# Moving the samples' moba queries into the compression stage, the page scores beside the projections, and a conditioning pass into the key scores

## The chip, the cores and the metric

The kernel runs on one core of a Trainium2 chip, in one launch. The metric is the device time of that launch in microseconds (us). TensorE does the matrix products, VectorE and ScalarE the rest of the arithmetic, GpSimd (POOL) and SyncE (SP) issue most of the DMAs. Every engine works through its own instructions in order; semaphores tie them together.

## The reference, cut to what matters

Two layers of a transformer are computed for a prompt of 256 tokens and for 8 samples that decode one token each over a past of 1024 tokens, all in float32. The first layer is attention, the second a state-space mixer (S5); each is followed by an MLP. Four times an adaptive norm takes a row `c` through a 1024 x 3072 matrix to shift, scale and gate ("conditioning passes" 0 to 3; pass 1 belongs to the first MLP, pass 2 to the S5 layer).

```python
shift, scale, gate = adaln(c, ada_w, ada_b)         # one conditioning pass
h = modulate(x, norm_g, shift, scale)
mq, mk, mv, nq, kc, vc, ks, vs, kw, vw, gt = attn_project(h, w_in, qk_g)   # 2840 columns
o_moba = moba_attention(mq, past_mk, past_mv, ...)  # 8 heads; pages chosen by their mean score
o_cmp, o_sel = nsa_cmp_sel(nq, kc, vc, ks, vs, ...) # 32-token blocks through a small MLP; chosen blocks
o_win = window_attend(nq, kw, vw, ...)
x = x + gate * (concat(o_moba, gt * (o_cmp, o_sel, o_win)) @ w_out)
```

For the samples, `mk`, `mv`, `kc`, `vc`, `ks`, `vs` of the past lie in paged caches (64 pages of 128 tokens), and `kw`, `vw` in a window state, all read from HBM.

## The kernel before

The program is written by hand for each engine; the order of an engine's code is the order of its work. On TensorE, until the output projection, it is:

1. Conditioning pass 0, with the transposes of the first cache units beside it.
2. The compression of the samples' `kc`, `vc` pages: 32 cache units are transposed and multiplied in two halves of 64 instructions each (L813; float32 products are two instructions each).
3. The projections: six panels of `w_in` of up to 512 columns. For each panel the samples' rows come first (eight products in four column groups, L843), then the prompt's two tiles of 128 tokens (L849), and between them the sum of the samples' partial rows (L855). Two sets of three PSUM banks alternate. After panel 1 the samples' moba queries (`MQ`) are normed on VectorE and spread over all partitions, one sample at a time (`spread_q`, L827), and ScalarE copies them to `qb`. From panel 1 on, one panel of conditioning pass 1 (`ada(1, ...)`, L724) follows each.
4. The page scores of moba run on VectorE: for each sample and pair of pages a product of the page's keys with the query (L2114) and a sum (L2118). Its end is the semaphore `moba_scored`.
5. TensorE waits for `moba_scored`, sums the scores (`gate_sum`, L876), does the prompt's compression (L896); VectorE chooses pages and does the softmax (`soft(0, ...)`).
6. The moba values, 8 rounds of 8 units of 256 KB (`moba_pv`, L946). Between rounds 0 to 2, two panels each of conditioning pass 2 (`ada(2, ...)`). After round 3 the second compression layer (L961), then the prompt's moba heads in pairs (`pair_scores`, `pair_turn`, `pair_values`) among rounds 4 to 7. The pairs wait for `kc_copied`, VectorE's copy of the compressed keys.
7. The NSA key scores: 24 units (16 of selected keys, 8 of window keys): `turn_keys(n)` transposes a unit, ScalarE copies it, `score_keys(n - 1)` multiplies; `beside_keys(n)` holds small work. VectorE's second group of head norms of the prompt (`NQ`, `KSEL`, `KWIN`; L2309) lies beside it.
8. Selected values, the prompt's NSA heads in pairs, window values; then `w_out` at L1230.

Loads. SP issues the cache units into a ring `kv` of 8 slots, in the order of their use: compression units, moba keys, moba values, selected keys, window keys, selected values, window values. Each waits for `kv_free` of its slot, which TensorE or VectorE raises when the unit before it is used up. From value round 3 on POOL issues the odd units of the values and of the selected keys (`odd_values`, `odd_keys`). POOL also issues the weight panels (2 MB each) into a ring of four slots; `room(seq)` waits until the panel four earlier is used up (`mm_done`). The panel numbers are fixed: `w_in` 8, 9, 11, 13, 15, 17; pass 1 10, 12, 14, 16, 18, 19; the prompt's compression 20, 21; pass 2 22 to 27; `w_out` 30, 31.

Of the kernel before, what the change touches and what calls it, by code (L numbers as in the profile page):

```python
# [19 lines left out]
P = 128  # L20
# [41 lines left out]
W_OUT_START = 28  # L62
MLP_START = 30
# [170 lines left out]
def program(nc, I, O):  # L234
    scratch = nc.dram_tensor("toeplitz_rows", [16, 384], F32).ap()
    with ExitStack() as ctx:
# [51 lines left out]

        onehot = arena[0:33, 0:OH_ALL]
# [231 lines left out]
        def _(pool):  # L521
# [139 lines left out]
        def _(pe):  # L661
# [44 lines left out]
            def ada(n, mm_banks, dst, between=lambda i: None, first=0, end=6):  # L706
                row, lag = (late_row if n == 1 else ada_row), (2 if n in (0, 2) else 1)
# [79 lines left out]

            pe.wait_ge(N.bias_ev, 1)
# [9 lines left out]
            for half in range(2):  # L798
# [24 lines left out]
            def spread_q(col, banks):  # L823
                for b in range(TS):
                    if b >= 2:
                        pe.wait_ge(N.q_bc_ev, b - 1)
                    mm(banks[b % 2][:, 0:512], ident[0:TS, b:b + 1].to_broadcast([TS, P]), zs[:, col:col + 512],  # L827
                       start=True, stop=True).then_inc(N.q_bc, 1)


# [3 lines left out]
            pe.wait_ge(N.padded_ready, 1)  # L834
            for p in range(6):
                seq = W_IN_SEQ[p]
                w = min(512, IN_COLS - 512 * p)
                pe.wait_ge(ring_full[seq % SLOTS], panel_full(seq))
                samples = bank[3 * (p % 2) + 2]
                if p >= 2:  # L840
                    pe.wait_ge(N.z_ev, 3 * (p - 2) + 2)
                for k in range(KC):
                    last = mm(samples[group(k), 0:w], hs32[:, k, :], ring[:, seq % SLOTS, w * k:w * k + w], start=(k < 4), stop=(k >= 4))  # L843
                last.then_inc(N.zs_mm, 1)
                for t in range(2):
                    if p >= 2:
                        pe.wait_ge(N.z_ev, 3 * (p - 2) + 2 * t + 1)
                    for k in range(KC):
                        last = mm(bank[3 * (p % 2) + t][:, 0:w], hT[:, k, P * t:P * t + P],  # L849
                                  ring[:, seq % SLOTS, w * k:w * k + w], start=(k == 0), stop=(k == KC - 1))  # L850
                    last.then_inc(N.mm_done, 3 if t else 1)
                    if t == 0:

                        pe.wait_ge(N.zs_rows, p + 1)
                        mm(samples[0:TS, 0:w], cst[:, C_SL:C_SL + TS], zs_part[:, p % 2, 0:w], start=True, stop=True).then_inc(N.zs_sum, 1)  # L855
# [18 lines left out]

            pe.wait_ge(N.moba_scored, 1)
            mm(bank[0][:, 0:512], ones[:], s_raw, start=True, stop=True).then_inc(N.gate_sum, 1)  # L876
# [27 lines left out]
            own_m, own_s, own_w = own[:, 0:64], own[:, 64:128], own[:, 128:192]  # L904

            def sums_max(br, last_dim, mine):

                pe.wait_ge(N.mx_in, br + 1)
                out = max_of(br)
                last = tr(out[0:64, 0:P], last_dim)  # L910
                if mine is not None:
                    last = tr(out[0:64, P:P + 8], mine, 8)
                last.then_inc(N.mx_tr, 1)

            def sums_spread(br):
                pe.wait_ge(N.mx_diag, br + 1)
                mm(spread_of(br), ones[0:64, :], diag, start=True, stop=True).then_inc(N.mx_bc, 1)

            def sums(br, mine):
                pe.wait_ge(N.p_ready, br + 1)  # L920
                l = l_of(br)
                for half in range(2):
                    for par in range(2):
                        rows, cols = slice(64 * half + 32 * par, 64 * half + 32 * par + 32), slice(32 * half, 32 * half + 32)
                        last = mm(l[rows, :], (s_cs if br == 1 else lsum)[:, cols], ones[:, 0:1], start=True, stop=mine is None)
                        if mine is not None:
                            last = mm(l[rows, :], mine[:, cols], ones[0:8, 0:1], start=False, stop=True)
                last.then_inc(N.l_done, 1)

            sums_max(0, m1, own_m)  # L930
            sums_spread(0)
# [40 lines left out]
            pe.wait_ge(N.ada_row, 6 * 3)  # L972
# [1755 lines left out]
```

## Time and profile before

| | us |
|---|---|
| median of 3 runs | 1153.68 |
| lowest and highest run | 1152.95, 1155.2 |
| the profiled execution's own time | 1160.17 |
| its span, from first to last instruction | 1158.5 |
| mean granted clock of TensorE, share of full speed | 0.909 |

| engine | busy us | share of the span |
|---|---|---|
| TensorE products | 1018.8 | 88% |
| TensorE weight loads | 748.5 | 65% |
| VectorE | 432.8 | 37% |
| ScalarE | 264.4 | 23% |
| POOL | 137.3 | 12% |

The shares are means over stages with different limits: what a change in one stage is worth is read from that stage. All times below are microseconds from the span's start. Line numbers (L...) are those of the kernel before. In a timeline a row holds the start, the length, the engine, the line, the operation, the tiles and the count of one or of several merged instructions; idling just ahead of it and what ended it stand in brackets.

### The profile page before, as it was taken

The numbers are of one execution on the slowest core, as the hardware profiler recorded it, in microseconds if no ns is written. First come the engines' busy times: TensorE is split into PE (matmuls) and PEld (weight loads), VectorE is DVE, ScalarE is ACT, GpSimd is POOL, SyncE is SP. The second block draws the span as 40 slices with busy tenths as digits, with TensorE's granted clock in tenths as the row PEclk, the third lists the DMA queues.
The fourth block names the chain that finished last, engine by engine and source line by source line (L and its number), as shares of the span: only waits on it lengthen the run. The fifth ranks groups of instructions, "written<-read, shape, count | busy, mean of one in ns | idle before, by whom it ended". The sixth has DMA issues, their size and how long they took to land.

```text
span 1158.5 us, 20171 instructions
## 1 busy us (share of the span) xinstructions
PE 1018.8 (88%) x7924; PEld 748.5 (65%) x7924; DVE 432.8 (37%) x958; ACT 264.4 (23%) x570; POOL 137.3 (12%) x180
## 2 busy tenths in 40 slices
PE   4868999984688877799989999996779999999998
PEld 2646633342144554487878888875568888878886
DVE  0354027887423537315996200028912220000000
ACT  2253122111024425214123432013111221100001
POOL 1010000011024210000110111111112111101110
PEclk9779998995798757799999999996789999999999
DMA  9993537998977583306734443453474444444441
GB/s 319 325 300 111 191 133 251 392 344 306 402 261 241 148 315 119 96 1 156 269 112 145 145 135 120 145 174 112 135 210 120 139 145 145 146 144 144 146 145 37
DMA packets 105578, 215.08 MB, mean 186 GB/s; under 512 B 20560, under 2 KB 53136, under 8 KB 105401
## 3 DMA queue, kind: packets, MB, share of 16 engines
q0 software_dynamic: 40160, 153.20, 39.1%
q1 hardware_dynamic: 63434, 57.81, 15.9%
q10 hardware_dynamic: 1904, 2.94, 0.7%
q8 instruction: 58, 0.95, 0.3%
q14 instruction: 22, 0.18, 0.0%
HBM read 210.63 MB, written 7.48 MB: 188 GB/s over the span
## 4 chain that ended last, share of the span: by engine, by line
PE 66%; DVE 13%; DMA 8%; SPq 6%; issue 5%; ACT 2%; DVEq 0%; POOL 0%; ACTq 0%; POOLq 0%
PE psum L1283 20%; PE psum L1274 14%; PE psum L1499 5%; DMA sb_arena<-in_cache_moba_kv 5%; PE psum L665 3%; PE psum L813 3%; SPq L394 3%; PE psum L1230 3%; PE psum L1244 3%; DVE sb_sq L2114 3%; DVE sb_sq L2118 3%; SPq L445 3%; PE psum L849 2%; PE psum L724 2%; DMA sb_arena<-in_cache_nsa_kv 1%
## 5 line engine op out<-in xcount | busy, mean ns | idle before, releaser
L1283 PE MATMUL psum<-sb_arena,sb_ring 128*128 128x264 f32 x1024 | 230.8, 389 | 2.5 <-DVE sb_arena L2367 2.3
L1283 PEld LDWEIGHTS psum<-sb_arena,sb_ring 128*128 128x128 f32 x1024 | 195.8, 191 | 36.4 <-issue 3.1
L1274 PE MATMUL psum<-sb_hT,sb_ring 128*128 128x264 f32 x896 | 200.2, 386 | 0.0
L1274 PEld LDWEIGHTS psum<-sb_hT,sb_ring 128*128 128x128 f32 x896 | 170.2, 190 | 28.6
L665 PE MATMUL psum<-sb_cst,sb_arena 128*128 128x128 f32 (+3 forms) x451 | 81.6, 322 | 36.2 <-DVE sb_arena L2147 9.0
L665 PEld LDWEIGHTS psum<-sb_cst,sb_arena 128*128 128x128 f32 (+3 forms) x451 | 57.7, 162 | 55.6 <-issue 28.3
L2374 DVE SCALAR_TENSOR_TENSOR sb_xT<-psum,sb_mods,sb_xT 128x256 f32<-128x256 f32 (+1 forms) x16 | 7.7, 484 | 224.4 <-PE psum L1283 224.4
L849 PE MATMUL psum<-sb_ring,sb_hT 128*128 128x512 f32 (+1 forms) x192 | 79.4, 567 | 0.0
L849 PEld LDWEIGHTS psum<-sb_ring,sb_hT 128*128 128x128 f32 x192 | 35.6, 190 | 44.1 <-issue 39.8
L2367 DVE TENSOR_TENSOR sb_arena<-sb_arena x16 | 19.7, 1257 | 109.6 <-ACT sb_arena L1803 51.9
L601 POOL DMA_DIRECT2D sb_ring<-in_mlp_w x28 | 24.7, 883 | 300.3 <-issue 145.8
L1499 PE MATMUL psum<-sb_sq,sb_ring 128*128 128x264 f32 x256 | 58.1, 386 | 0.0
L1499 PEld LDWEIGHTS psum<-sb_sq,sb_ring 128*128 128x128 f32 x256 | 48.7, 190 | 8.1
L608 POOL DMA_DIRECT2D sb_ring<-in_mlp_w x32 | 28.3, 883 | 212.1 <-PE psum L1283 147.6
L724 PE MATMUL psum<-sb_ring,sb_cT 128*32 128x512 f32 x288 | 43.0, 704 | 11.7 <-DMA sb_ring<-in_attn_ada_w 10.5
L2114 DVE TENSOR_TENSOR sb_sq<-sb_arena 128x512 f32<-128x512 f32 x64 | 41.9, 689 | 11.2 <-ACT sb_arena L1628 5.2
L946 PE MATMUL psum<-sb_arena 128*32 128x512 f32 x128 | 37.3, 701 | 6.5 <-DMA sb_arena<-in_cache_moba_kv 6.4
L2118 DVE TENSOR_REDUCE sb_sq<-sb_sq 128x1024 f32 x32 | 39.0, 1220 | 4.8 <-DVE sb_sq L2114 1.3
L2030 DVE COPY sb_arena<-psum 64x256 f32<-64x256 f32 x64 | 27.3, 426 | 33.7 <-PE psum L665 32.6
L1783 ACT COPY sb_arena<-psum 32x2048 f32<-32x2048 f32 x16 | 29.7, 1857 | 30.8 <-PE psum L665 30.5
L813 PE MATMUL psum<-sb_arena,sb_ring 128*128 128x256 f32 x128 | 32.1, 417 | 1.0 <-ACT sb_arena L1585 1.0
L1230 PE MATMUL psum<-sb_hT,sb_ring 128*128 128x264 f32 x128 | 32.4, 412 | 0.3 <-issue 0.3
(446 smaller groups left out, 1162.7 us busy)
## 6 DMA issues: line engine op xcount, KB each, us to landing
sb_ring<-in_mlp_w POOLq DMA_DIRECT2D x64, 1024.0 KB, 6.4
sb_arena<-in_cache_moba_kv SPq DMA_DIRECT2D x108, 256.0 KB, 6.7
sb_ring<-in_attn_ada_w POOLq DMA_DIRECT2D x6, 2048.0 KB, 20.8
sb_ring<-in_mlp_ada_w POOLq DMA_DIRECT2D x6, 2048.0 KB, 10.4
sb_ring<-in_ssm_ada_w POOLq DMA_DIRECT2D x6, 2048.0 KB, 17.4
sb_ring<-in_mlp_ada_w POOLq DMA_DIRECT2D x12, 1024.0 KB, 6.7
sb_ring<-in_attn_w_in POOLq DMA_DIRECT2D x5, 2048.0 KB, 11.5
sb_arena<-in_cache_nsa_kv SPq DMA_DIRECT2D x64, 128.0 KB, 2.8
```

The costliest lines, as they stand in the source:

```text
L394: _, values = nc.values_load_multi_w_load_instructions(pt[0:1, DS(first, n)], [engine], min_val=0, max_val=POOL - 1)
L665: return nc.tensor.transpose(out, in_, ident[0:rows, 0:rows])
L724: last = mm(mm_banks[i % len(mm_banks)][group(k), 0:512], cT[:, k, :], ring[:, seq % SLOTS, 512 * k:512 * k + 512], start=(k < 4), stop=(k ...
L813: last = mm(bank[kind][:, 0:256], w1k[kind][:, i, :], at(pairs[:, 4096 * kind + P * i:], (2048, 2), (1, P)), start=(i == 0), stop=(i == CM ...
L849: last = mm(bank[3 * (p % 2) + t][:, 0:w], hT[:, k, P * t:P * t + P], ring[:, seq % SLOTS, w * k:w * k + w], start=(k == 0), stop=(k == KC ...
L946: mm(bank[5][rows, 0:512], p_of(half, r // 2, pg), kv[:, seq % KVS, :], start=(r == 0 and pg < 2), stop=(r == 7 and pg == 7)).then_inc(kv_ ...
L1230: last = mm(bank[ch][:, 0:T], ring[:, seq % SLOTS, 512 * k + P * ch:512 * k + P * ch + P], hT[:, k, :], start=(k == 0), stop=(k == KC - 1))
L1274: last = mm(bank[m % 4][:, 0:T], panels[:, j, 256 * k + P * ch:256 * k + P * ch + P], hT[:, k, :], start=(k == 0), stop=(k == KC - 1))
L1283: last = mm(bank[2 * pair + c][:, 0:T], panels[:, j, 256 * f + P * c:256 * f + P * c + P], actT[:, 8 * j + f, :], start=(j == 0 and f == 0 ...
L1499: last = mm(bank[b][:, 0:T], panels[:, seq % SLOTS, 256 * k + P * zi:256 * k + P * zi + P], yT[:, k, :], start=(k == 0), stop=(k == KC - 1))
L2114: tt(prod[:, 512 * (pg % 2):512 * (pg % 2) + 512], kv[:, pg, :], qb[:, DS(b, 1), :].rearrange("p b c -> p (b c)"), ALU.mult).then_inc(kv_f ...
L2118: last = red(sraw_b[:, DS(b, 1), 8 * (pg - 1):8 * (pg + 1)].rearrange("p b c -> p (b c)"), prod.rearrange("p (h d) -> p h d", d=64), AX, A ...
```

## The change

- The samples' products with `w_in` panel 0 move into half 0 of the compression (bank 6), the sum of their rows too; ScalarE copies the queries to a buffer `zq`, VectorE norms them there. The eight spreads move into half 1 of the compression, one behind every second product of its first kind.
- The projections use one set of three banks (0, 1, 2) in place of two.
- VectorE scores the pages ahead of the samples' own moba keys; the root of those keys' norms stands on ScalarE behind panel 4. `gate_sum` stands on TensorE behind panel 4 (bank 3), the maximum (`moba_max`) and its spread (`moba_spread`) beside the last two panels of pass 1.
- Pass 2 moves from the moba values into the key scores, ahead of units 10, 13, 15, 18, 21 and 23 (bank 7, turned into bank 5). POOL loads its first four panels behind the moba values, the fifth behind odd key unit 9, the sixth behind unit 13; POOL's wait for `moba_scored` is gone. Its sums (`mods_evac(2)`) move to just ahead of `w_out`'s outputs.
- The second group of head norms moves from the key scores to just ahead of the moba pairs.

```diff
+ADA2_AT = (10, 13, 15, 18, 21, 23)
...
+        zq = pbuf[0:TS, 1024:1536]
...
             pool.wait_ge(N.c_loaded, 64)
-            pool.wait_ge(N.moba_scored, 1)
-            load_ada(SEQ["ada2"], I["ssm_ada_w"][0])
             for r in range(3, TS):
                 odd_values(r)
-            for u in range(1, 16, 2):
+
+            def load_ada2(first, end):
+                load_ada(SEQ["ada2"], I["ssm_ada_w"][0], first, end)
+
+            load_ada2(0, 4)
+            for u in (1, 3, 5, 7, 9):
                 odd_keys(u)
+            load_ada2(4, 5)
+            for u in (11, 13):
+                odd_keys(u)
+            load_ada2(5, 6)
+            odd_keys(15)
...
+            def spread_q(b, banks):
+                if b == 0:
+                    pe.wait_ge(N.zs_normed, 1)
+                if b >= 2:
+                    pe.wait_ge(N.q_bc_ev, b - 1)
+                mm(banks[b % 2][:, 0:512], ident[0:TS, b:b + 1].to_broadcast([TS, P]), zq, start=True, stop=True).then_inc(N.q_bc, 1)
...
+            def sample_rows(p, samples):
+                seq, w = W_IN_SEQ[p], panel_width(p)
+                for k in range(KC):
+                    last = mm(samples[group(k), 0:w], hs32[:, k, :], ring[:, seq % SLOTS, w * k:w * k + w], start=(k < 4), stop=(k >= 4))
+                last.then_inc(N.zs_mm, 1)
+
+            def sample_sum(p, samples):
+                w = panel_width(p)
+                pe.wait_ge(N.zs_rows, p + 1)
+                mm(samples[0:TS, 0:w], cst[:, C_SL:C_SL + TS], zs_part[:, p % 2, 0:w], start=True, stop=True).then_inc(N.zs_sum, 1)
...
+                        if half == 0 and kind == 0 and i == 8:
+                            pe.wait_ge(N.padded_ready, 1)
+                            pe.wait_ge(ring_full[W_IN_SEQ[0] % SLOTS], panel_full(W_IN_SEQ[0]))
+                            sample_rows(0, bank[6])
+                        if half == 0 and kind == 1 and i == 2:
+                            sample_sum(0, bank[6])
+                        if half and kind == 0 and i % 2:
+                            spread_q(i // 2, bank[6:8])
...
+                    if p >= 2:
+                        pe.wait_ge(N.z_ev, 3 * (p - 1) + 2)
+                    sample_rows(p, bank[2])
...
-                if p == 1:
-
-                    pe.wait_ge(N.zs_normed, 1)
-                    spread_q(MQ, bank[6:8])
-                    pe.wait_ge(N.q_bc_ev, 8)
+                if p == 4:
+                    pe.wait_ge(N.moba_scored, 1)
+                    mm(bank[3][:, 0:512], ones[:], s_raw, start=True, stop=True).then_inc(N.gate_sum, 1)
+                if p == 5:
+                    pe.wait_ge(N.z_ev, 17)
+                    moba_max()
                 if p:
                     ada(1, bank[6:7], bank[7], first=p - 1, end=p)
+            moba_spread()
             ada(1, bank[6:7], bank[7], first=5)
...
-            for r in range(3):
+            for r in range(4):
                 moba_pv(r)
-                ada(2, bank[2:4], bank[6], first=2 * r, end=2 * r + 2)
-            moba_pv(3)
...
+                if n in ADA2_AT:
+                    i = ADA2_AT.index(n)
+                    if i:
+                        pe.wait_ge(N.osum_ready, 2)
+                    ada(2, bank[7:8], bank[5][:, 256:], first=i, end=i + 1)
...
-                if p == 0:
-                    act.wait_ge(N.head_sums, 1)
-                    f(sss[:, 0:8], sss[:, 0:8], ACT.Sqrt).then_inc(N.head_roots, 1)
-                elif p == 1:
+                if p == 4:
                     act.wait_ge(N.head_sums, 2)
                     f(sss[:, 8:16], sss[:, 8:16], ACT.Sqrt).then_inc(N.head_roots, 1)
-                    spread_evac(bank[6:8])
...
+            head_norms(zf, ss, GROUPS[1:], sqf, 2, 5)
+            scaled(z_heads, ss, GROUPS[1:], GAINS[2:], 2).then_inc(N.z_normed, 1)
+            dve.wait_ge(N.z_normed, 2)
             dve.wait_ge(N.cmp2_mm, 1)
             cp(kvp, bank[4][0:8, 64:320])
             cp(kvc, bank[7][:, 0:512]).then_inc(N.kc_copied, 1)
-
-            mods_evac(2)
...
             dve.wait_ge(N.osum_ready, 2)
-            head_norms(zf, ss, GROUPS[1:], sqf, 2, 6)
-            then(scaled(z_heads, ss, GROUPS[1:], GAINS[2:], 2))
-            dve.sem_inc(N.z_normed, 1)
...
+            mods_evac(2)
             shift_columns(1)
```

## Rows read from the trace of the kernel before

**Rows 1.** The page: the chain that ended last, by line, share of the span.
```profile
PE psum L1283 20%; PE psum L1274 14%; PE psum L1499 5%; DMA sb_arena<-in_cache_moba_kv 5%; PE psum L665 3%; PE psum L813 3%; SPq L394 3%; PE psum L1230 3%; PE psum L1244 3%; DVE sb_sq L2114 3%; DVE sb_sq L2118 3%; SPq L445 3%; PE psum L849 2%; PE psum L724 2%; DMA sb_arena<-in_cache_nsa_kv 1%
```

**Rows 2.** Timeline of TensorE, 110 to 200 us: start, length, instruction, count [idle before].
```profile
117.84 15.64 PE L813 MATMUL psum<-sb_arena,sb_ring 128*128 128x256 f32 x64 [1.01 <-ACT sb_arena L1585]
...
134.56 1.93 PE L843 MATMUL psum<-sb_ring,sb_arena 128*32 128x512 f32 x16 [1.08 <-issue]
...
136.41 7.13 PE L849 MATMUL psum<-sb_ring,sb_hT 128*128 128x512 f32 x16
...
143.48 1.03 PE L855 MATMUL psum<-sb_arena,sb_cst 128*8 128x512 f32 x2
...
168.44 10.58 PE L827 MATMUL psum<-sb_arena,sb_cst 8*128 8x512 f32 x16
...
179.69 3.29 PE L724 MATMUL psum<-sb_ring,sb_cT 128*32 128x512 f32 x16 [0.68 <-ACT sb_arena L1628]
```

**Rows 3.** Timeline of TensorE, 199 to 500 us.
```profile
237.73 1.92 PE L724 MATMUL psum<-sb_ring,sb_cT 128*32 128x512 f32 x16
...
255.09 1.16 PE L870 MATMUL psum<-sb_cst,sb_arena 128*64 128x64 f32 x32
...
274.13 3.65 PE L896 MATMUL psum<-sb_ring,sb_arena 128*32 128x128 f32 x64
...
334.89 0.50 PE L989 MATMUL psum<-sb_arena 64*128 64x128 f32 x4 [0.67 <-ACT sb_arena L1664]
...
370.82 1.09 PE L665 MATMUL psum<-sb_cst,sb_arena 128*128 128x128 f32 x4
...
396.79 0.66 PE L665 MATMUL psum<-sb_cst,sb_arena 128*128 128x128 f32 x4
```

**Rows 4.** Timeline of VectorE, 95 to 300 us.
```profile
169.26 0.19 DVE L2060 RECIPROCAL sb_arena<-sb_arena 8x8 f32<-8x8 f32 x1 [5.59 <-ACT sb_arena L1647]
...
180.17 1.29 DVE L2114 TENSOR_TENSOR sb_sq<-sb_arena 128x512 f32<-128x512 f32 x2 [5.17 <-ACT sb_arena L1628]
...
271.98 0.10 DVE L2123 COPY sb_arena<-sb_sq 128x1 f32<-128x1 f32 x1
...
280.87 0.29 DVE L2149 TENSOR_REDUCE sb_arena<-psum 64x1 f32<-64x136 f32 x1 [0.52 <-PE psum L665]
...
283.96 1.07 DVE L2163 TENSOR_REDUCE sb_arena<-sb_arena 128x32 f32<-128x256 f32 x2 [0.93 <-ACT sb_arena L1671]
```

**Rows 5.** Busy time by stretch: PE, PEld, DVE, ACT, POOL, then PEclk, DMA, GB/s.
```profile
200.00:240.00 40.00, 40.00 (x248) 15.60 (x244) 35.73 (x43) 6.52 (x12) 4.44 (x6) 1.00 0.98 363
```

**Rows 6.** Timeline of VectorE, 296 to 440 us.
```profile
331.91 0.41 DVE L2191 COPY sb_arena<-psum 8x256 f32<-8x256 f32 x1 [27.68 <-PE psum L966]
...
392.61 1.10 DVE L2052 TENSOR_TENSOR sb_sq<-sb_arena 128x512 f32<-128x512 f32 x3
...
400.00 1.90 DVE L2070 TENSOR_TENSOR sb_arena<-sb_arena 128x1024 f32<-128x1024 f32 x3
```

**Rows 7.** Timeline of SP's queue, 255 to 480 us.
```profile
400.58 71.23 SPq L445 DMA_DIRECT2D sb_arena<-in_cache_nsa_kv  x64
```

**Rows 8.** Timeline of ScalarE, 180 to 500 us.
```profile
183.06 0.59 ACT L1579 COPY sb_arena<-psum 128x512 f32<-128x512 f32 x1 [3.42 <-PE psum L724]
...
278.24 1.28 ACT L1658 ACT_TABLE_LOAD   x1
```

**Rows 9.** Timeline of POOL, 0 to 560 us.
```profile
355.00 1.16 POOL L570 DMA_DIRECT2D sb_arena<-in_cache_moba_kv  x2 [0.64 <-PE psum L946]
...
409.40 1.78 POOL L533 DMA_DIRECT2D sb_ring<-in_attn_w_out  x2 [16.66 <-PE psum L1085]
...
411.18 3.51 POOL L596 DMA_DIRECT2D sb_ring<-in_mlp_w  x4
```

**Rows 10.** Landing of the last two w1 panels, issued at 412.9 and 413.8 (line 596).
```profile
DMA to landing us min/median/max: 24.0/25.2/26.3
```

**Rows 11.** Landing of the pass-1 panel that is issued at 151.87 (line 533).
```profile
DMA to landing us min/median/max: 8.5/8.5/8.5
```

More of the change, by code:

```diff
@@ L820, in _, with sums_max, sums_spread, sums @@
                     last.then_inc(N.cmp_mm, 1)
[L823 to L828, printed above, removed]
+            own_m, own_s, own_w = own[:, 0:64], own[:, 64:128], own[:, 128:192]
+            def sums_max(br, last_dim, mine):
+                pe.wait_ge(N.mx_in, br + 1)
+                out = max_of(br)
+                last = tr(out[0:64, 0:P], last_dim)
+                if mine is not None:
+                    last = tr(out[0:64, P:P + 8], mine, 8)
+                last.then_inc(N.mx_tr, 1)
+            def sums_spread(br):
+                pe.wait_ge(N.mx_diag, br + 1)
+                mm(spread_of(br), ones[0:64, :], diag, start=True, stop=True).then_inc(N.mx_bc, 1)
+            def sums(br, mine):
+                pe.wait_ge(N.p_ready, br + 1)
+                l = l_of(br)
+                for half in range(2):
+                    for par in range(2):
+                        rows, cols = slice(64 * half + 32 * par, 64 * half + 32 * par + 32), slice(32 * half, 32 * half + 32)
+                        last = mm(l[rows, :], (s_cs if br == 1 else lsum)[:, cols], ones[:, 0:1], start=True, stop=mine is None)
+                        if mine is not None:
+                            last = mm(l[rows, :], mine[:, cols], ones[0:8, 0:1], start=False, stop=True)
+                last.then_inc(N.l_done, 1)
+            def moba_max():
+                sums_max(0, m1, own_m)
+            def moba_spread():
+                sums_spread(0)
             normed(0)
@@ L834, in _ @@
             pe.wait_ge(N.padded_ready, 1)
+            pe.wait_ge(N.q_bc_ev, 8)
             for p in range(6):
-                seq = W_IN_SEQ[p]
-                w = min(512, IN_COLS - 512 * p)
+                seq, w = W_IN_SEQ[p], panel_width(p)
                 pe.wait_ge(ring_full[seq % SLOTS], panel_full(seq))
[L839 to L843, printed above, removed]
@@ L903, in _ @@
             last.then_inc(N.pb_mm, 1)
[L904 to L931, printed above, removed]
             sums(0, own_m)
@@ L1611, in _, with spread_evac @@
             nc.scalar.copy(pbias, bank[5][:, 0:2]).then_inc(N.pb_ev, 1)
+            act.wait_ge(N.tz_stored, 16)
+            act.wait_ge(N.zs_mm, 1)
+            nc.scalar.copy(zs_part[:, 0, :], bank[6][:, 0:512]).then_inc(N.zs_rows, 1)
+            act.wait_ge(N.zs_sum, 1)
+            nc.scalar.copy(zq, bank[6][0:TS, 0:512]).then_inc(N.z_ev, 1)
+            act.wait_ge(N.head_sums, 1)
+            f(sss[:, 0:8], sss[:, 0:8], ACT.Sqrt).then_inc(N.head_roots, 1)
+            def spread_evac(banks):
+                for b in range(TS):
+                    act.wait_ge(N.q_bc, b + 1)
+                    nc.scalar.copy(qb[:, b, :], banks[b % 2][:, 0:512]).then_inc(N.q_bc_ev, 1)
             for half in range(2):
@@ L1746, in evac_keys, with ada2_evac @@
                     nc.scalar.copy(keysT[:, n % 2, :], bank[2 + n % 2][:, 0:512]).then_inc(N.keys_ev, 1)
+            def ada2_evac(i):
+                ada_evac(2, bank[7:8], first=i, end=i + 1)
             evac_keys(0, 2)
-            act.wait_ge(N.head_sums, 5)
+            act.wait_ge(N.head_sums, 6)
             f(ssc[:, 0:4], ssc[:, 0:4], ACT.Sqrt)
@@ L2123, in _ @@
             cp(m1[:, 0:1], s_raw[:, 0:1]).then_inc(N.moba_scored, 1)
+            dve.wait_ge(N.z_ev, 5)
+            head_norms(zsf, sss, ((MK, 8, 8),), pbuf[0:8], 1, 2)
+            then(scaled(zs_heads, sss, ((MK, 8, 8),), ((MK, 8, 1),), 1))
+            then(tt(pbuf[0:8, 0:512], zq, zs[:, MK:MK + 512], ALU.mult))
+            then(red(sss[:, 0:8], pbuf[0:8, 0:512].rearrange("p (h d) -> p h d", d=64), AX, ALU.add))
+            then(stt(out=sss[:, 0:8], in0=sss[:, 0:8], scalar=SCALE, in1=biasO[:, 0:8], op0=ALU.mult, op1=ALU.add))
+            then(own_logits(0, 0))
+            then(nc.vector.memset(pbuf[:, 0:2048], 0.0))
             def logits(dst, raw, tiles, first_page, heads):
@@ L2131, in _ @@
             dve.wait_ge(N.gate_sum, 1)
-            then(red(g4, at(bank[0], (16, 32), (1, 8), (8, 2)), AX, ALU.add))
+            then(red(g4, at(bank[3], (16, 32), (1, 8), (8, 2)), AX, ALU.add))
             then(red(m1, at(g4, (32, 8), (1, 8), (8, 4)), AX, ALU.min))
```

96 lines of the change are left out of this document (46 added, 50 removed).

## The prediction, made before the change ran

> **What bounds the kernel now.** I read the chain that ended last first: by line the long TensorE stages after 490 us dominate it, but it also holds the page loads of the moba keys and values, VectorE's page scores (L2114, L2118) and instructions of SP's own queue (L394, L445) [rows 1]. All of the change lies ahead of 490 us, so I then went through the timelines of that part engine by engine. Four stretches matter.
>
> Projections, 134 to 256 us: TensorE is busy throughout. In the middle it spreads the samples' moba queries (10.58 us) and stands 0.68 us before the first panel of pass 1, which then takes 3.29 us where a later one takes 1.92 [rows 2, 3]. VectorE cannot score a page before these queries exist: it idles up to 180.17 and scores until 272.0 [rows 4]. TensorE, done at 256.2, waits for it. From 200 to 240 TensorE is busy for all 40 us, VectorE for 35.7, and the DMA engines are at 0.98 with 363 GB/s [rows 5]. So the scores are bound by their late start, and a little by DMA.
>
> Moba values, 286 to 332: pass 2's six panels and the values share DMA. VectorE has nothing to do for 27.7 us before 331.9 [rows 6].
>
> Key scores, 368 to 416: small TensorE work; a unit takes 1.73 us on average (370.82 to 396.79 for fifteen) [rows 3].
>
> Selected values: SP issues their 64 loads in one stretch from 400.58 for 71.2 us [rows 7]; it starts when the key units give up their buffers, and TensorE's pairs wait for it at its end. What delays key unit 16 therefore delays all that follows, one to one.
>
> **Part by part, on the times of the profiled execution.**
>
> *Queries in the compression.* Half 0 gains eight sample products (1.93) and their sum (1.03): 3.0 us [rows 2]. Half 1 gains eight spreads of two 512-column passes; sixteen such passes take 7.1 [rows 2]. ScalarE copies one out (0.59 [rows 8]) while TensorE does the next two compression products, so no wait is added. VectorE's norms of these queries lie beside half 0's remaining products; their price, if that cover is gone, is about 4 us. The projections then start at 134.6 + 10.1 = 144.7. They lose 3.0 for panel 0's samples, 10.6 for the spread, 0.7 of idling, and 1.4 of the slow panel: 15.7. The fourth pass-1 panel, at 237.73 before, comes 5.6 earlier, at 232.1. One output bank in place of two costs nothing: each copy (0.6) is hidden under the next eight sample products and the other tile's 7.1.
>
> *Scores beside the projections.* The last query copy lies at 117.8 + 3.0 + 7.8 (half the 15.6 of half 1) + 7.1 + 0.6 = 136.3. At the old pace (91.8 us) the scores end at 228, before TensorE asks for them at 232.1. Bounds: 223 without any waits for pages; 237 if DMA decides: about 33.6 MB (nine weight panels, 56 key units) from 144.7 on at 363 GB/s takes 93 us.
>
> *The chain behind them.* VectorE next needs the second root, which now stands in ScalarE's queue behind panel 4's copies: 232.1 + 0.6 + a table load of 1.28 [rows 8] + 0.2 = 234.2. Queued behind that root on ScalarE are the copies that TensorE's next panels wait for; they lose nothing as long as the scores are in by 232. The samples' own keys take 5.7 (from 169.26 to 175.0, where the idling before 180.17 begins), and gate and maximum took 8.9 with the gate sum inside, which now precedes them [rows 4]; so the maximum is there at 246 to 249. TensorE meets it with two panels to go, and I charge 2 us of waiting. Otherwise its 18.5 us from 237.73 to 256.2 are unchanged, and gate sum and maximum parts add 2: 254.6, then the prompt's compression (3.65) to 259 with its copies [rows 3]. ScalarE needs 5.5 for two table loads, gelu, and exp up to VectorE's sums (1.07): 264.3, where the old time is 285.0 [rows 4, 8].
>
> *Second group of head norms.* It moves out of the key stage (392.6 to 401.9: 9.3 us) to just ahead of the moba pairs. Its old cover was TensorE's key work; its new one would be the 27.7 us of idling, but with pass 2 gone that idling closes. VectorE then runs 19.2 (285.0 to 304.2) + 9.3 + 1.0 of copies without a gap: 264.3 + 29.5 = 293.8 [rows 4, 6]. Values: three more rounds of 2.1 MB at 363 GB/s and SP's issue, which I put at 7 each, then 1.9 for the last and 2.5 for the second compression layer: 266 + 21 + 4.4 = 291. VectorE ends last. The first pair scores come at 293.9 in place of 334.9: **41 us gained**; 36 with the late scores, 43 if TensorE never waits.
>
> *Pass 2 in the key scores.* The six panel loads no longer wait for the page scores; they move behind 20 value loads in POOL's queue and between its odd key units. POOL now issues four panels as soon as its last value loads are out (355.0 + 1.16), ahead of the odd key units in the same queue. No row shows a unit behind panels; the nearest is two w_out and four w1 panels, the same 8.4 MB: issued from 409.4, landing in the order of issue, the last issued at 413.8 and landing 26.3 us later, at 440.1 [rows 9, 10]. So 30.7 us, and unit 1 lands at about 387.5 in old times; TensorE wanted it at 370.8. Of these 16.7 I charge 15, because VectorE's work falls into the hold (bounds 0, not held, and 18). Units 11 and 15 now wait for POOL, which must first see panels 0 and 1 used up, and their data stand behind a fresh panel: 8.5 alone [rows 11] + 0.7 for the unit's 0.26 MB at 363 GB/s = 9.2. Unit 11 comes directly after panel 0: 9.2 less one unit's work, +7.5. Between panel 1 and unit 15 lie two units and panel 2: +3.2 (bounds for both together: half of it and 13). Panels 0 to 2 on TensorE: 2.5 each between 1.92 and 3.29 [rows 2, 3]: +7.5. Slow units after the hold: +2 (0 to 5). Sum **+35** at unit 16, so also at SP's 400.58; low bound 14 (unit 1 not held, half of the two refills, one slow unit), high 44. Panels 3 to 5 delay the end of the keys a little more, but the pairs behind it wait for SP's loads, not for the keys. Pass 2's two final VectorE operations move to just ahead of w_out's first output and lie beside its first products: nothing; uncovered, under 1 us.
>
> From w_out on nothing changes. Sum: −41 + 35 = −6. The profiled execution took 1160.2, 6.5 above the median of the runs; the sum makes it 1154.2, and against the median 1153.7 − 6.0 = **1147.7 us**.
>
> **Rivals.**
> *The small loads are not held by the panels.* Then unit 1 is in time and units 11 and 15 wait only for POOL's own issue; the give-back is 14, net −27: 1127. The Trainium skill's "DMA: Bandwidth & Descriptors", section "Queues, rings and completion order", says that completion is not in order for one issuing engine, which would allow this, and also that each ring's descriptors are taken up in order. By these landings the second part decides, and I give the rival little.
> *TensorE is slow through the whole key stage (the other side).* Four transposes took 1.09 at unit 1 and 0.66 at unit 16 [rows 3]. Each hold leaves TensorE idle; if it takes up work slowly after each, units 10 to 16 cost 0.65 more each (4.6 instead of the 2 charged), three panels 3.3 with slow turns (+3), and the moba pairs, which now start after VectorE's 29.5 us, begin slowly too (+3): −6 + 8.6 is net +2.6, 1156.3. It decides once unit 16 is over 41 later against the moba pairs than before. For it: key units ran slowly for most of the old stage too. Against: SP's loads of the pairs hide part.
> *The scores are bound by DMA.* They end at 237, the gain is 36, net −1: 1152.7. For it: 0.98 at 363 GB/s; against it: with the same two streams from 200 to 240 VectorE was still busy for 35.7 of 40.
>
> **Chances.** Forecast (net −13 to +1, own range 1141 to 1155) 0.60; loads not held 0.13; slow key stage 0.22; DMA-bound scores 0.05. 0.2% is 2.3 us, about what a measurement of this kernel can tell from no change. Faster: 0.43 of the forecast and the unheld loads, 0.56. Same: 0.15 and 0.03, 0.18. Slower: 0.02, 0.22 and 0.02, 0.26. The range goes from part of the unheld case to past the slow one: 1135 to 1158.
>
> **What would show it.** First page score at about 136, last at 228; no long TensorE gap before the prompt's compression; first pair scores near 294; VectorE without a long gap before them. Key unit 1 waiting for a POOL load some 15 us, unit 11 about 7, unit 15 about 3. SP's selected loads starting near 394. Wrong if unit 1 doesn't wait, if the pairs start after 300, or if those loads start before 385 or after 400.

## The result, and the profile after

The changed kernel takes 1179.49 us (median of 4 runs, 1176.24 to 1185.9) where the kernel before takes 1154.44 (4 runs, 1152.95 to 1157.68): 1.0225 times as long, 95% interval [1.0173, 1.0278]. The forecast was 1147.7, with a range to 1158. The profiled execution of the changed kernel took 1176.24, its span is 1174.5, 16.0 longer than before's. That is less than the 25 between the medians because before's profiled execution was above its median and this one is the fastest of its four; what makes the other three up to 10 us longer isn't shown by any trace here.

The places of the prediction, in the timeline of TensorE, first from the compression's second half (half 1) on:

```profile
118.31 1.10 PE L845 MATMUL psum<-sb_arena,sb_ring 128*128 128x256 f32 x4 [1.01 <-ACT sb_arena L1617]
119.34 1.12 PE L804 MATMUL psum<-sb_arena,sb_cst 8*128 8x512 f32 x2
...
122.50 1.95 PE L845 MATMUL psum<-sb_arena,sb_ring 128*128 128x256 f32 x4
124.38 2.07 PE L804 MATMUL psum<-sb_arena,sb_cst 8*128 8x512 f32 x2
...
146.41 8.92 PE L845 MATMUL psum<-sb_arena,sb_ring 128*128 128x256 f32 x32
156.41 13.97 PE L911 MATMUL psum<-sb_ring,sb_hT 128*128 128x512 f32 x32 [1.08 <-issue]
...
243.83 1.02 PE L918 MATMUL psum<-sb_sq,sb_ones 128*128 128x512 f32 x2
...
308.78 0.50 PE L1017 MATMUL psum<-sb_arena 64*128 64x128 f32 x4 [0.68 <-ACT sb_arena L1700]
```

L845 is a compression product (L813 before), L804 a spread. Four products and a spread took 1.1 each at first; from 122.5 on each of the two takes nearly twice that, with no idling in brackets. Half 1 lasts from 118.31 to 155.33, 37.0 us, where it was 15.64 [rows 2]; the projections start at 156.41 in place of 134.56. The gate sum at 243.83 (L918) shows that TensorE did not wait for the page scores; the pair scores start at 308.78 in place of 334.89 [rows 3]. Busy time and granted clock (PEclk, a share of 2.4 GHz) in the three parts of half 1 (columns as in [rows 5]):

```profile
118.30:122.50 4.20, 4.19 (x12) 1.92 (x13) 0.00 (x0) 0.59 (x1) 0.00 (x0) 1.00 0.72 246
122.50:146.40 23.90, 23.90 (x37) 9.93 (x36) 0.00 (x0) 3.52 (x6) 0.00 (x0) 0.50 0.12 45
146.40:155.30 8.90, 8.90 (x33) 7.23 (x32) 7.21 (x9) 0.59 (x1) 0.00 (x0) 0.80 0.43 133
```

While spreads alternate with products, TensorE is busy in all 23.9 us, and yet has 0.50 of its clock, 1.2 GHz. The clock comes back among the 32 products that have no spreads between them.

VectorE, the first score, the end of the scores and the wait ahead of the pairs:

```profile
147.56 1.29 DVE L2153 TENSOR_TENSOR sb_sq<-sb_arena 128x512 f32<-128x512 f32 x2 [29.36 <-ACT sb_arena L1655]
...
239.50 0.10 DVE L2162 COPY sb_arena<-sb_sq 128x1 f32<-128x1 f32 x1
...
305.80 0.41 DVE L2242 COPY sb_arena<-psum 8x256 f32<-8x256 f32 x1 [3.78 <-PE psum L995]
```

The scores run from 147.56 to 239.5 (180.17 to 272.0 before [rows 4]): 91.9 us, their old pace. The 27.68 of idling ahead of the pairs [rows 6] are down to 3.78.

The key stage, TensorE: unit 0, then each unit that waits, and unit 16:

```profile
343.67 1.09 PE L675 MATMUL psum<-sb_cst,sb_arena 128*128 128x128 f32 x4 [1.82 <-DMA sb_arena<-in_cache_nsa_kv]
...
362.58 1.12 PE L675 MATMUL psum<-sb_cst,sb_arena 128*128 128x128 f32 x4 [16.32 <-DMA sb_arena<-in_cache_nsa_kv]
...
394.01 1.11 PE L675 MATMUL psum<-sb_cst,sb_arena 128*128 128x128 f32 x4 [8.69 <-DMA sb_arena<-in_cache_nsa_kv]
...
397.09 2.91 PE L734 MATMUL psum<-sb_ring,sb_cT 128*32 128x512 f32 x16
...
411.28 1.12 PE L675 MATMUL psum<-sb_cst,sb_arena 128*128 128x128 f32 x4 [7.07 <-DMA sb_arena<-in_cache_nsa_kv]
...
412.88 1.12 PE L675 MATMUL psum<-sb_cst,sb_arena 128*128 128x128 f32 x4
```

Unit 0 comes 24.7 earlier than before (368.35), unit 16 16.1 later (396.79 [rows 3]). Between them, units 1, 11 and 15 wait 16.32, 8.69 and 7.07. SP's selected loads follow unit 16, as they did [rows 7], and POOL's queue shows what stands ahead of the waiting units (panels at L535, odd key units at L578):

```profile
416.69 71.78 SPq L447 DMA_DIRECT2D sb_arena<-in_cache_nsa_kv  x64
```

```profile
329.98 3.53 POOL L535 DMA_DIRECT2D sb_ring<-in_ssm_ada_w  x4
333.51 2.15 POOL L578 DMA_DIRECT2D sb_arena<-in_cache_nsa_kv  x4
...
400.34 0.90 POOL L535 DMA_DIRECT2D sb_ring<-in_ssm_ada_w  x1 [7.06 <-PE psum L734]
402.24 2.32 POOL L578 DMA_DIRECT2D sb_arena<-in_cache_nsa_kv  x4 [1.00 <-issue]
```

The DMAs issued from 333 to 336 (median us to landing, last column): the last panel, odd unit 1 on POOL's queue, and three pieces of an even unit on SP's.

```profile
sb_ring<-in_ssm_ada_w POOLq DMA_DIRECT2D x1, 2048.0 KB, 29.0
sb_arena<-in_cache_nsa_kv POOLq DMA_DIRECT2D x4, 64.0 KB, 27.4
sb_arena<-in_cache_nsa_kv SPq DMA_DIRECT2D x3, 64.0 KB, 10.4
```

64 KB behind the panels in the same queue take 27.4 us; the same 64 KB on SP's queue, beside the same panels, take 10.4. In the kernel before, with no panels about (issued from 359 to 363), both took 2.3. The chain that ended last, by line, has changed as this says:

```profile
PE psum L1315 19%; PE psum L1306 13%; PE psum L911 6%; PE psum L1531 5%; DMA sb_arena<-in_cache_nsa_kv 4%; PE psum L845 3%; SPq L396 3%; PE psum L1262 3%; SPq L447 3%; PE psum L675 2%; PE psum L734 2%; DMA sb_arena<-in_cache_moba_kv 2%; SPq L507 1%; PE psum L1276 1%; DMA sb_ring<-in_attn_ada_w 1%
```

VectorE's page scores (3% in each of two lines [rows 1]) are gone from it; the loads of the NSA units hold 4% in place of 1%.

### The profile page after: what moved, and what is told of

Read it like the earlier page. It is cut to its first block, busy times and chain, and to the rows that moved or that the text cites. A ratio compares the mean times of both kernels' runs of the same rounds, so it can differ in the third digit from the quotient of the medians.

```text
span 1174.5 us, 20166 instructions
## 1 busy us (share of the span) xinstructions
PE 1018.7 (87%) x7924; PEld 740.1 (63%) x7924; DVE 432.6 (37%) x958; ACT 262.6 (22%) x568; POOL 137.4 (12%) x180
## 4 chain that ended last, share of the span: by engine, by line
PE 66%; DMA 9%; SPq 8%; issue 7%; DVE 7%; ACT 2%; POOL 1%; POOLq 0%; DVEq 0%; ACTq 0%
PE psum L1315 19%; PE psum L1306 13%; PE psum L911 6%; PE psum L1531 5%; DMA sb_arena<-in_cache_nsa_kv 4%; PE psum L845 3%; SPq L396 3%; PE psum L1262 3%; SPq L447 3%; PE psum L675 2%; PE psum L734 2%; DMA sb_arena<-in_cache_moba_kv 2%; SPq L507 1%; PE psum L1276 1%; DMA sb_ring<-in_attn_ada_w 1%
## 5 line engine op out<-in xcount | busy, mean ns | idle before, releaser
L1315 PEld LDWEIGHTS psum<-sb_arena,sb_ring 128*128 128x128 f32 x1024 | 194.2, 190 | 36.3 <-issue 3.1
L1306 PE MATMUL psum<-sb_hT,sb_ring 128*128 128x264 f32 x896 | 201.7, 388 | 0.6 <-DMA sb_ring<-in_mlp_w 0.6
L675 PE MATMUL psum<-sb_cst,sb_arena 128*128 128x128 f32 (+3 forms) x451 | 77.8, 311 | 66.0 <-DMA sb_arena<-in_cache_nsa_kv 42.8
L675 PEld LDWEIGHTS psum<-sb_cst,sb_arena 128*128 128x128 f32 (+3 forms) x451 | 55.1, 156 | 85.1 <-DMA sb_arena<-in_cache_nsa_kv 43.3
L611 POOL DMA_DIRECT2D sb_ring<-in_mlp_w x28 | 24.7, 883 | 301.8 <-PE psum L1276 140.2
L2153 DVE TENSOR_TENSOR sb_sq<-sb_arena 128x512 f32<-128x512 f32 x64 | 41.9, 689 | 35.4 <-ACT sb_arena L1655 29.4
L1531 PEld LDWEIGHTS psum<-sb_sq,sb_ring 128*128 128x128 f32 x256 | 48.6, 190 | 8.2
L734 PE MATMUL psum<-sb_ring,sb_cT 128*32 128x512 f32 x288 | 42.5, 715 | 10.4 <-DMA sb_ring<-in_attn_ada_w 10.2
L845 PE MATMUL psum<-sb_arena,sb_ring 128*128 128x256 f32 x128 | 41.1, 482 | 1.0 <-ACT sb_arena L1617 1.0
L845 PEld LDWEIGHTS psum<-sb_arena,sb_ring 128*128 128x128 f32 x128 | 29.6, 241 | 18.3 <-issue 12.2
## 6 DMA issues: line engine op xcount, KB each, us to landing
sb_ring<-in_ssm_ada_w POOLq DMA_DIRECT2D x6, 2048.0 KB, 14.3
```

Source lines behind the costliest of these rows:

```text
L675: return nc.tensor.transpose(out, in_, ident[0:rows, 0:rows])
L734: last = mm(mm_banks[i % len(mm_banks)][group(k), 0:512], cT[:, k, :], ring[:, seq % SLOTS, 512 * k:512 * k + 512], start=(k < 4), stop=(k ...
L1306: last = mm(bank[m % 4][:, 0:T], panels[:, j, 256 * k + P * ch:256 * k + P * ch + P], hT[:, k, :], start=(k == 0), stop=(k == KC - 1))
L1315: last = mm(bank[2 * pair + c][:, 0:T], panels[:, j, 256 * f + P * c:256 * f + P * c + P], actT[:, 8 * j + f, :], start=(j == 0 and f == 0 ...
L1531: last = mm(bank[b][:, 0:T], panels[:, seq % SLOTS, 256 * k + P * zi:256 * k + P * zi + P], yT[:, k, :], start=(k == 0), stop=(k == KC - 1))
L2153: tt(prod[:, 512 * (pg % 2):512 * (pg % 2) + 512], kv[:, pg, :], qb[:, DS(b, 1), :].rearrange("p b c -> p (b c)"), ALU.mult).then_inc(kv_f ...
```

## The experiments

Two theories had to be tested, each for one half of the loss: that the 8-row spreads bring TensorE's clock down (some 14 us), and that units behind panels in POOL's queue are held (some 32). All variants are timed beside the kernel before on the same chip; ratios are to it. The kernel before took 1156.0 to 1156.5 beside them and 1154.4 in the result, so a difference in us to the changed kernel holds to within about 2.

### Spreads over 128 rows

```diff
-                mm(banks[b % 2][:, 0:512], ident[0:TS, b:b + 1].to_broadcast([TS, P]), zq, ...)
+                mm(banks[b % 2][:, 0:512], ident[:, b:b + 1].to_broadcast([P, P]), pbuf[:, 1024:1536], ...)
...
+            then(nc.vector.memset(pbuf[:, 1024:1536], 0.0))
```

> The changed kernel, but the eight spreads in half 1 of the compression multiply by all 128 rows (120 of them zero) in place of 8; same columns, same result. Theory 1 (the 8-row spreads bring TensorE's granted clock down from 2.4 to 1.2 GHz in half 1, which costs the compression products beside them too): the granted clock stays near 1.0 from 118 to the end of half 1, half 1 takes about 23 us in place of 37.0, all that follows comes about 14 us earlier, and the time falls by 10 to 15, to about 1166. Rival (the clock falls for another reason, as the broken transposes ahead of half 1 or the change of weights at every product): half 1 takes 35 to 37 us again and the time stays at 1176 to 1183.

Measured: 1161.34 (1160.31 to 1162.36), ratio 1.0045 [1.0001, 1.0089], 18 under the changed kernel. TensorE:

```profile
114.34 1.10 PE L845 MATMUL psum<-sb_arena,sb_ring 128*128 128x256 f32 x4 [1.22 <-ACT sb_arena L1617]
115.28 1.02 PE L804 MATMUL psum<-sb_arena,sb_cst 128*128 128x512 f32 x2
...
128.19 7.07 PE L845 MATMUL psum<-sb_arena,sb_ring 128*128 128x256 f32 x32
136.34 13.97 PE L911 MATMUL psum<-sb_ring,sb_hT 128*128 128x512 f32 x32 [1.08 <-issue]
```

Half 1 takes 20.9 (114.34 to 135.26), 16.1 less, though each spread now has sixteen times the rows. Order, columns and alternation of weights are the same, so none of these is the reason. That half 1 also starts 4.0 earlier is no part of this: its start lies between 114.2 and 120.7 in the profiled executions of the kernels with this change. Theory 1 holds; the key stage still waits 17.10 at unit 1.

### Spreads in one burst behind half 1

```diff
-                        if half and kind == 0 and i % 2:
-                            spread_q(i // 2, bank[6:8])
...
                     last.then_inc(N.mm_done, 8)
+                    for b in range(TS):
+                        spread_q(b, bank[6:8])
```

> The changed kernel, but the eight 8-row spreads stand in one burst behind the last compression product of half 1 (in place of one behind every second product). Theory 1 (the 8-row spreads themselves bring the granted clock down, and in the changed kernel the compression products beside them pay for it): the 64 products of half 1 take their 15.7 us of before at full clock, the clock falls inside the burst, which takes 9 to 11, and the projections start near 146 in place of 156.4; the time falls by 8 to 12, to about 1169. Rival (half 1 is slow because of what lies ahead of it, or because two kinds of products alternate with a change of weights each): in the first case the 64 products take about 30 us again; in the second the burst runs at full clock and takes under 6.

ScalarE's copies of the queries move behind half 1 with them.

Measured: 1169.47, ratio 1.0101 [1.0074, 1.0128], 10 under the changed kernel.

```profile
116.64 15.74 PE L845 MATMUL psum<-sb_arena,sb_ring 128*128 128x256 f32 x64 [1.00 <-ACT sb_arena L1617]
132.31 9.31 PE L804 MATMUL psum<-sb_arena,sb_cst 8*128 8x512 f32 x16
142.50 16.54 PE L911 MATMUL psum<-sb_ring,sb_hT 128*128 128x512 f32 x32 [0.87 <-ACT sb_arena L1655]
```

The products keep the 15.7 of the kernel before, behind the same transposes, so the transposes are not what made half 1 longer. The burst starts fast and ends slow (granted clock 0.93 from 134 to 138, 0.50 from 138 to 146), and the first products of the projections pay 2.6 for it (16.54 against 13.97). Theory 1 in each number.

### Spreads over 32 rows

The edit of the first variant with 32 in place of 128 rows.

> The changed kernel with the eight spreads over 32 rows (24 of them zero), where it has 8 and an earlier variant 128. Theory 1 (the rows of the spread decide the clock): something between the two, granted clock in half 1 above 0.6 but under 1.0, half 1 between 25 and 34 us, time between 1164 and 1176. Rival 1 (as good as 8 rows): half 1 stays at 35 to 37 us, time 1176 to 1183. Rival 2 (zero rows as such are enough, 32 of them too): half 1 takes about 22 us, time about 1162.

Measured: 1183.16, ratio 1.0194 [1.0116, 1.0271]; half 1 takes 40.2 (120.73 to 160.95).

```profile
122.28 2.07 PE L804 MATMUL psum<-sb_arena,sb_cst 32*128 32x512 f32 x2
124.28 2.08 PE L845 MATMUL psum<-sb_arena,sb_ring 128*128 128x256 f32 x4
```

My theory expected something in between, and missed: 32 rows are no better than 8 (rival 1, whose 35 to 37 us were exceeded too). In this execution the clock was down before the first spread, from 121.2 on: the four products ahead of it took 1.61 in place of 1.10. So the run shows that 32 rows keep the clock at 1.2 GHz, not that they bring it down, while beside 128 rows it is at 2.4, with zeros in the added rows in either case. Numbers of rows between 32 and 128 weren't tried.

### All panels behind the odd key units

```diff
-ADA2_AT = (10, 13, 15, 18, 21, 23)
+ADA2_AT = (18, 19, 20, 21, 22, 23)
...
-            load_ada2(0, 4)
-            for u in (1, 3, 5, 7, 9):
+            for u in range(1, 16, 2):
                 odd_keys(u)
...
+            load_ada2(0, 6)
```

> The changed kernel, but POOL issues all odd key units first and the six panels of pass 2 behind them; pass 2 stands ahead of units 18 to 23. Theory 1 (the odd units are held because they stand behind 2 MB panels in POOL's queue): units 1, 11 and 15 wait under 1 us each, unit 16 comes about 28 us after unit 0 (69 in the changed kernel), SP's selected loads start near 376 in place of 416.7; the panels then hold units 18 to 23 somewhat, and the time falls by 25 to 35, to about 1150. Rival (bandwidth: 12.6 MB more in this stage cost their 35 us wherever they are queued): unit 16 is early, but the window units, or the 64 selected loads, take as much longer, and the time falls by less than 15, to no less than 1165.

Measured: 1154.71 (1149.66 to 1164.5), ratio 0.9998 [0.9932, 1.0063], 25 under the changed kernel. No unit up to 16 waits for its load; from unit 0 to unit 16 it takes 30.8 (345.87 to 376.66) where it took 69.2. The queue was the reason for the waits. But SP's selected loads start at 399.75 and not at 376, for the rival's reason: they stand behind the eight window units, which SP issues in 28.35 us (8.04 in the kernel before). The DMAs issued from 360 to 402, here and, second, those from 385 to 402 in the kernel before:

```profile
sb_ring<-in_ssm_ada_w POOLq DMA_DIRECT2D x6, 2048.0 KB, 17.7
sb_arena<-in_state_nsa_win SPq DMA_DIRECT2D x8, 256.0 KB, 21.0
```

```profile
sb_arena<-in_state_nsa_win SPq DMA_DIRECT2D x8, 256.0 KB, 4.2
```

The window units stand in another queue than the panels and still land in 21.0 in place of 4.2, while DMA moves 390 GB/s from 384 to 400. SP then issues the selected loads for 78.15 us (71.23 before [rows 7]). These rows are from the slowest of the four executions (1164.5). So both theories have a part: the waits at units 1, 11 and 15 are the queue's, and some of the gain goes to bandwidth.

### Two panels in place of four ahead of unit 1

```diff
-            load_ada2(0, 4)
+            load_ada2(0, 2)
             for u in (1, 3, 5, 7, 9):
                 odd_keys(u)
-            load_ada2(4, 5)
+            load_ada2(2, 5)
```

> The changed kernel, but POOL issues two panels of pass 2, not four, ahead of the odd key units, the next three behind unit 9 and the last behind unit 13. Theory 1 (an odd unit waits until the panels ahead of it in POOL's queue have landed, some 5.8 us each): unit 1 waits 16.3 less 11.6, about 5, units 11 and 15 wait 7 to 9 as before because a fresh panel still stands ahead of each, unit 16 comes 10 to 12 earlier, and the time falls by 8 to 12, to about 1169. Rival (the wait at unit 1 has a fixed part that does not go with the number of panels): unit 1 still waits 11 or more and the time falls by less than 5.

Measured: 1169.04, ratio 1.0126 [1.0083, 1.0169], 10 under the changed kernel. Unit 1:

```profile
347.64 1.11 PE L675 MATMUL psum<-sb_cst,sb_arena 128*128 128x128 f32 x4 [3.51 <-DMA sb_arena<-in_cache_nsa_kv]
```

It waits 12.8 less, 6.4 for each panel taken away; units 11 and 15, each still behind a fresh panel, wait 8.76 and 7.22, as in the changed kernel. The hold goes with the panels ahead; of a fixed part nothing shows.

### Panels ahead of the moba values

```diff
+            load_ada2(0, 4)
             for r in range(3, TS):
                 odd_values(r)
...
-            load_ada2(0, 4)
             for u in (1, 3, 5, 7, 9):
```

> The changed kernel, but POOL issues the first four panels of pass 2 ahead of the odd moba values (as the kernel before did), while TensorE still uses them in the key stage; the last two stay where the change has them. Theory 1 (the odd key units pay for the panels ahead of them in the queue; moved ahead of the values, the same 8.4 MB take DMA time from the values, of which some was free): unit 1 waits under 2 in place of 16.3, units 11 and 15 still 7 to 9, the first pair scores come 4 to 10 later than 308.8, and the time falls by 6 to 12, to about 1170. Rival (the moba values had the DMA time to spare): the pairs come at most 2 later and the time falls by 14 or more, to 1165 or less.

Measured: 1167.79 (10 runs), ratio 1.009 [1.0054, 1.0126], 12 under the changed kernel. Unit 1 doesn't wait, units 11 and 15 wait 9.48 and 7.14, and the pair scores come at 318.13, 9.4 later. From 275 to 309 DMA is at 0.99 and 370 GB/s, where the changed kernel has 0.83 and 279. The values had a little DMA time to spare, not 8.4 MB of it.

### One part alone: queries and scores, or pass 2

Pass 2 back among the moba values (its loads, its place between rounds 0 to 2 and its copies as before; queries, scores and head norms as in the change):

> The queries, the page scores and the head norms as in the changed kernel, pass 2 back among the moba values as before. Theory 1 (the move of the queries is worth the 11 us by which the first moba value now comes earlier, in spite of the slow half 1, and all the loss is pass 2's): the values start near 275.5, the first pair scores near 324 (334.9 before), SP's selected loads near 390 (400.6), and the time is 8 to 14 under the kernel before, about 1143. Rival (the values and pass 2 were bound by DMA, so an earlier start is lost there): the pairs start after 331 and the time is within 3 us of before.

Measured: 1148.79 (1140.07 to 1154.07), ratio 0.9929 [0.9864, 0.9994]. In its profiled execution, the fastest of the four, the first moba value comes at 269.53, the pair scores at 318.08, SP's selected loads at 382.69. All three are earlier than expected; in that execution half 1 started at 114.16 and took 35.4. The median is 7.7 under the kernel before, just short of the 8 to 14 expected, and the interval just excludes no change: the move of the queries gains a little, slow clock and all.

Pass 2 moved alone, from the kernel before:

> The kernel before with pass 2 alone moved as in the change (panels behind the moba values, pass 2 ahead of units 10, 13, 15, 18, 21, 23); queries and head norms as before. Theory 1 (pass 2 gives 12 to 16 us back in the moba values and costs about 41 in the key stage): the first pair scores come near 320 in place of 334.9, unit 1 waits about 16, units 11 and 15 about 8 each, and the time is 22 to 30 over before, about 1180. Rival (the 41 us arise only together with the earlier start, because the panels then meet other loads): the key stage grows by no more than 15 and the time is within 3 us of before.

Measured: 1185.64, ratio 1.0262 [1.0212, 1.0312]. The pair scores come at 315.79, 19.1 earlier (more than the 12 to 16 expected), unit 0 at 351.75 (16.6 earlier), units 1, 11 and 15 wait 15.94, 9.21 and 6.98, and SP's selected loads start at 424.88, 24.3 later than before: 40.9 given back in the key stage. The two parts' own ratios, less 0.7% and plus 2.6%, make 1.9%, and the whole change 2.25%: they add within their intervals.

### Both causes removed

The 128-row spreads with all panels behind the odd units:

> The changed kernel with the 128-row spreads and with all panels of pass 2 behind the odd key units. Theory 1 (the two faults, the slow clock and the queue, are independent and their gains of 18 and 25 add): time about 1137, between 1132 and 1142. Rival (with an earlier start the window units, which those panels slow down, decide more): the gains overlap and the time is 1145 or more.

Measured: 1139.2 (1137.22 to 1144.02), ratio 0.986 [0.9802, 0.9919], 40 under the changed kernel where the two gains alone were 18 and 25: they add. The 128-row spreads with pass 2 among the moba values:

> The 128-row spreads, and pass 2 back among the moba values: the moved queries and scores alone, without the slow clock. Theory 1 (the two effects add): the first moba value comes near 256, half 1 takes 23 us, and the time is that of the variant without the 128-row spreads less 14 to 18, about 1132, some 2% under before. Rival (with pass 2 there the values are bound by DMA, and an earlier start meets a DMA already full): it falls by less than 8, to no less than 1141.

Measured: 1133.33 (1128.69 to 1138.3), ratio 0.9805 [0.9765, 0.9846]; first moba value at 259.39. In that kernel TensorE stands for ScalarE's copy of a panel, which waits behind VectorE's second head norms. What TensorE waited for from 255 to 310 (us in total, times, longest):

```profile
PE psum L716 <- ACT sb_hT L1602: 15.8, 2, 15.3
```

Four copies ahead of that root:

```diff
+            ada_evac(2, bank[2:4], end=4)
             act.wait_ge(N.head_sums, 5)
...
-            ada_evac(2, bank[2:4])
+            ada_evac(2, bank[2:4], first=4)
```

> As the variant with the 128-row spreads and pass 2 among the moba values, but ScalarE copies the first four panels of pass 2 ahead of the second root of the head norms, for which it waits on VectorE. In the variant without 128-row spreads TensorE stood 15.3 us for such a copy. Theory 1 (that wait sets the pace of the value rounds): the wait goes and the time falls by 5 to 10 against that variant, to about 1125. Rival (DMA moves about 400 GB/s through that wait, so the values are bound by DMA anyway): TensorE waits for values and panels as long, and the time is within 3 us of that variant.

Measured: 1130.31 (1127.88 to 1138.66), ratio 0.98 [0.9757, 0.9843], not to be told from the variant without that edit. The wait shrinks from 15.8 to 6.1, others come in its place, and the pair scores come 48.7 behind the first moba value as they did (48.6). The same view of this kernel:

```profile
PE psum L716 <- ACT sb_hT L1602: 6.1, 2, 5.7
PE psum L969 <- DMA sb_arena<-in_cache_moba_kv: 4.3, 5, 1.5
```

The rival holds: DMA sets the pace of these rounds. It moved 399 GB/s from 255 to 282 with the long wait, and 400 from 253 to 280 without it. All three kernels of this section beat both the kernel before and the changed one.

## Why the prediction was wrong

**The step that failed most: the eight spreads.** "Eight spreads of two 512-column passes; sixteen such passes take 7.1" took the price from 128-row products (L849). The rows of the spreads themselves stood beside it: 10.58 for sixteen 8-row passes, and a slow panel of 3.29 behind them [rows 2]. The trace of the kernel before holds the cause too: at the end of these spreads TensorE was busy without a break and had 0.50 of its clock (columns as in [rows 5]).

```profile
176.00:179.00 3.00, 3.00 (x4) 0.64 (x2) 0.00 (x0) 0.81 (x2) 0.00 (x0) 0.50 0.22 81
```

The prediction even credited that tail as a gain for the projections, and moved the spreads to among 64 products without charging it there. Measured, half 1 took 37.0 where 22.7 were reckoned. The 128-row variant shows the mechanism: the clock, not the passes.

**The projections and scores** went by the plan, later by this: 87.4 from their start to panel 4's end, as predicted to the tenth, and scores of 91.9 at the old pace. DMA did not bind them (a rival, 0.05): VectorE waited 4.0 in all for pages, and 3.9 before.

**The chain behind them** took 30.0 to the first sums of the softmax (32.2 predicted). **The pairs** then came 34.9 later, not 29.6: not VectorE's second head norms ended last, which were done at 302.0, but the values and the compression's second layer at 305.7. The three value rounds were under-priced by some 5 us. So 26 of the forecast 41 us were gained at the pair scores and 24.7 at key unit 0.

**Pass 2 in the key scores: right in mechanism, short in size.** 40.8 were given back (unit 0 was 24.7 early, unit 16 is 16.1 late) against 35. Unit 1 waited 16.3 (15 predicted), unit 11 8.7 (7.5), the panels on TensorE took 7.7 (7.5), slow units about 1 (2). The mis-sized term is unit 15: 7.1 against 3.2. Its data came 10.9 behind its panel's issue and not 9.2, since POOL needs 4.2 to issue the panel and the unit's four pieces (400.34 to 404.56), and only 4.0 of work lay between.

So of the 22 us between the forecast −6 and the measured +16 in the profiled executions, 16 are gain that didn't come, 6 give-back. The 16 are 14.3 in half 1, 5.3 from the softmax's sums to the pairs and 1.4 from there to unit 0, less 2.5 by which half 1 began earlier than reckoned and 2.2 in the chain behind the scores. The 2.5 says nothing of the change, since the start of half 1 differs by more between executions. The prediction's 0.2%, as what a measurement can tell from no change, was too fine: the interval of this result reaches 0.5% to either side.

**The rivals.** That the small loads are not held is refuted by the 27.4 us to landing and by the panel-by-panel fall of the wait. The Trainium skill's "DMA: Bandwidth & Descriptors", section "Queues, rings and completion order", says, where it treats the queues of SP and ScalarE, that a ring's descriptors are taken up in order: unit 1, in POOL's queue, agrees. The same section says that a DMA engine takes turns between its queues, a packet at a time; the window units of another queue, slowed to 21.0 but not held to the panels' end, agree with that, and no run here shows the turns themselves. (With all panels behind the odd units, a window unit issued between 370 and 371 landed after 11.7 us, the last of the four panels issued from 370 to 373.7 after 25.8.) The rival on the other side, a TensorE that is slow through the key stage, had the right sign for another reason: what is left for slow units there, once waits and panels are taken off, is about 1 us, while the slow clock that mattered lay in the compression.

## What to carry to other kernels

Price an operation from its own rows, with its shape and with what came directly behind it; a short operation that slows the engine costs most where it is mixed with long ones, and then it can pay to make it larger. Before loads of different size share an issuing queue, count the bytes ahead of each small one: here two 2 MB panels fewer ahead of a unit shortened its wait by 12.8 us, and moving all panels behind the units changed the time by 25. Large loads belong where the DMA engines idle, and a small load beside them is slowed on another queue too (10.4 us in place of 2.3).

## What the runs showed of the hardware

TensorE's clock fell to 1.2 GHz without an idle moment: in half 1 it was busy for 36.99 of 37.0 us and had 0.50 of its clock for 24 of them. The Trainium skill's "TensorE: Matmul & The Clock Gate", section "Why this matters for your kernels", advises to avoid idle gaps between bursts against such a fall, and gives a 32-row product the time of a 128-row one. Near the second lie the first spreads at full clock (1.12 for two passes of 8 rows, 1.02 for two of 128); 32 rows ran at 1.2 GHz only (2.07, as with 8). The first isn't enough here, and the measurement decides: with spreads of full rows, even of zeros, in the same order, the clock was at 2.4 GHz.

The moment of the fall is not fixed. In the changed kernel the first spread started at 119.34 and the first slow instruction at 122.50. In other executions the clock was down before any spread, behind the transposes ahead of half 1, which stop and start: in the kernel before (TensorE busy for 9.74 of the 15.8 us from 102 to 117.8, then 0.50 of its clock from 118.5 to 121) and in the 128-row kernel with pass 2 among the moba values (0.50 from 117 to 120), as with 32 rows and in two more kernels with 8. In the kernel before and in that 128-row kernel it was back at 1.00 from 122 on, in the latter with the spreads going on; beside spreads of 8 or 32 rows it stayed at 0.50 until these were over. So the few-row spreads do two things here: they bring the clock down, and they keep it from coming back. In all the profiled executions with spreads among the products half 1 took 35.4 to 41.9 us with 8 rows (five kernels), 40.2 with 32 (one) and 20.9 to 22.6 with 128 (four).
